# Attention scores of one head at a time, in place of two heads of two groups

## The diff under test

A step now takes one head `t_` in both branches (`a` = 0, 1), where it took two heads, one of each group, in one branch. Both score sets of a step thus read the same 64 partitions of `qkT3` and the same query slice. The steps remain eight of two sets. The scores of the first branch are issued in the first half of a step and those of the second branch in the second half, behind the value product and the transposes of that half; before, both were issued in the first half. The order of the matmuls changes too: 128 and 256 columns of one set follow each other, where the two of 128 columns came first and then the two of 256. The wait ahead of scores now asks for the row maximum of the set before the previous one. On VectorE the bias and the gate are taken by the new numbering; its operations are the same in number and size.

```diff
-            def attn_scores(w):
-
-                m, a = w // 2, w % 2
-                if w:
-                    pe.wait_ge(fx_m, 8 + 2 * w)
-                qk = [(qkT3[64 * g:64 * g + 64, m, :], qkT3[64 * g:64 * g + 64, 4 + a, :]) for g in range(2)]
-                for g, (q, k) in enumerate(qk):
-                    pe.matmul(ps[:, 2 + g, 0:P], q[:, 0:P], k[:, 0:P], start=True, stop=False, skip_group_check=True)
-                for g, (q, k) in enumerate(qk):
-                    pe.matmul(ps[:, 2 + g, P:384], q[:, P:T], k[:, 0:T], start=False, stop=True,
-                              skip_group_check=True).then_inc(fx_z, 1)
+            def attn_scores(t_, a):
+                h = t_
+                g, m, lo = h // 4, h % 4, 64 * (h // 4)
+                v = 2 * t_ + a
+                if v >= 2:
+                    pe.wait_ge(fx_m, 8 + v - 1)
+                q, k = qkT3[lo:lo + 64, m, :], qkT3[lo:lo + 64, 4 + a, :]
+                pe.matmul(ps[:, 2 + a, 0:P], q[:, 0:P], k[:, 0:P], start=True, stop=False, skip_group_check=True)
+                pe.matmul(ps[:, 2 + a, P:384], q[:, P:T], k[:, 0:T], start=False, stop=True,
+                          skip_group_check=True).then_inc(fx_z, 1)
...
-            def attn_pv(w, g):
-                m, a = w // 2, w % 2
-                pe.wait_ge(tr_free, attn_tr[2 * w + g] + 1)
-                pv(zb(PT, g), vS4[:, a, 0, g * HD:(g + 1) * HD], vS4[:, a, 1, g * HD:(g + 1) * HD], 4 * g + m,
-                   (0, 128, 256), w == 0 and g == 0).then_inc(fx_pv, 1)
...
+            def attn_pv(t_, a):
+                g = t_ // 4
+                pe.wait_ge(tr_free, attn_tr[2 * t_ + a] + 1)
+                pv(zb(PT, a), vS4[:, a, 0, g * HD:(g + 1) * HD], vS4[:, a, 1, g * HD:(g + 1) * HD], t_,
+                   (0, 128, 256), t_ == 0 and a == 0).then_inc(fx_pv, 1)
...
-                for g in range(2):
+                for a in range(2):
                     if 0 <= w - 2 < 8:
-                        attn_pv(w - 2, g)
+                        attn_pv(w - 2, a)
                     if 0 <= w - 1 < 8:
-                        attn_transposes(w - 1, g)
-                    if w < 8 and g == 0:
-                        attn_scores(w)
+                        attn_transposes(w - 1, a)
+                    if w < 8:
+                        attn_scores(w, a)
...
-                    m, a = w // 2, w % 2
-                    for g in range(2):
-                        row_max(8 + 2 * w + g, g, B[:, 4 * g + m, P:256], B[:, 4 * g + m, 0:256])
+                    for a in range(2):
+                        row_max(8 + 2 * w + a, a, B[:, w, P:256], B[:, w, 0:256])
...
```

More of the change, by code:

```diff
@@ L785, in _, with attn_transposes @@
             qk_transposes(1)
-            def attn_scores(w):
-                m, a = w // 2, w % 2
-                if w:
-                    pe.wait_ge(fx_m, 8 + 2 * w)
-                qk = [(qkT3[64 * g:64 * g + 64, m, :], qkT3[64 * g:64 * g + 64, 4 + a, :]) for g in range(2)]
-                for g, (q, k) in enumerate(qk):
-                    pe.matmul(ps[:, 2 + g, 0:P], q[:, 0:P], k[:, 0:P], start=True, stop=False, skip_group_check=True)
-                for g, (q, k) in enumerate(qk):
-                    pe.matmul(ps[:, 2 + g, P:384], q[:, P:T], k[:, 0:T], start=False, stop=True,
-                              skip_group_check=True).then_inc(fx_z, 1)
-            attn_tr = {}
-            def attn_pv(w, g):
-                m, a = w // 2, w % 2
-                pe.wait_ge(tr_free, attn_tr[2 * w + g] + 1)
-                pv(zb(PT, g), vS4[:, a, 0, g * HD:(g + 1) * HD], vS4[:, a, 1, g * HD:(g + 1) * HD], 4 * g + m,
-                   (0, 128, 256), w == 0 and g == 0).then_inc(fx_pv, 1)
-            def attn_transposes(w, g):
-                attn_tr[2 * w + g] = trs[0]
-                p_transposes(2 * w + g, g, fx_sc)
+            def attn_scores(t_, a):
[8 more added lines that the diff above has]
+                          skip_group_check=True).then_inc(fx_z, 1)
+            attn_tr = {}
+            def attn_pv(t_, a):
[3 more added lines that the diff above has]
+                   (0, 128, 256), t_ == 0 and a == 0).then_inc(fx_pv, 1)
+            def attn_transposes(t_, a):
+                attn_tr[2 * t_ + a] = trs[0]
+                p_transposes(2 * t_ + a, a, fx_sc)
             pe.wait_ge(tr_free, trs[0])
@@ L1707, in _ @@
                 if w < 8:
-                    m, a = w // 2, w % 2
-                    for g in range(2):
-                        row_max(8 + 2 * w + g, g, B[:, 4 * g + m, P:256], B[:, 4 * g + m, 0:256])
-                    for g in range(2):
-                        k = 8 + 2 * w + g
+                    for a in range(2):
+                        row_max(8 + 2 * w + a, a, B[:, w, P:256], B[:, w, 0:256])
+                    for a in range(2):
+                        k = 8 + 2 * w + a
                         dve.wait_ge(fx_p, k + 1)
[L1714 to L1717, removed]
+                        c2 = CO[:, 2 * a:2 * a + 2]
+                        link(dve.reciprocal(c2, SM[:, 16 + 2 * a:18 + 2 * a]))
+                        link(dve.tensor_tensor(c2, c2, G34[:, :, w, 1 + a], ALU.mult))
+                        p_ = zb(Pb, a)
                         dve.tensor_scalar(p_[:, 0:P], p_[:, 0:P], c2[:, 0:1], None, ALU.mult)
```

## The computation

```python
def nsa_attention(q, gates, k_cmp, v_cmp, k_slc, v_slc, k_win, v_win, rel_bias):
    ...
        ls = (jnp.einsum('bqghd,bgqkd->bghqk', qb, ks) * scale
              + bias_gh[g_ix5, h_ix5, t5_bucket(dist_s)[:, :, None]])
        p_s = masked_softmax(ls, mask_s[:, :, None])
        o_slc = jnp.einsum('bghqk,bgqkd->bqghd', p_s.astype(vs.dtype), vs)
        ...
        lw = jnp.einsum('bqghd,bkgd->bghqk', qb, kw) * scale + bias_gh[:, :, t5_bucket(dist_w)]
        p_w = masked_softmax(lw, mask_w)
        o_win = jnp.einsum('bghqk,bkgd->bqghd', p_w.astype(vw.dtype), vw)

        out = gb[..., 0:1] * o_cmp + gb[..., 1:2] * o_slc + gb[..., 2:3] * o_win
```

## Baseline

| | |
|---|---|
| median of 3 executions | 1447.13 us (1444.8 to 1447.32) |
| the profiled execution | 1447.13 us, span 1445.3 us |
| TensorE (PE) busy | 1028.2 us, 71% |
| VectorE (DVE) busy | 457.4 us, 32% |
| ScalarE (ACT) busy | 166.1 us, 11% |
| HBM traffic over the span | 348 GB/s |
| 370 to 475 us (has the changed stage) | PE 96.61 us busy, DVE 68.91, ACT 31.57, DMA share 0.48, granted clock 0.96 |
| 600 to 800 us (experts) | PE 116.62 us busy, DMA share 1.01, granted clock 0.80 |

### Its profile

One profiled execution on the slowest core, in us unless ns is written; L12 is line 12 of the kernel. 1 busy time (PEld: TensorE's weight loads), 2 busy tenths in 40 slices (PEclk: granted clock), 3 DMA queues, 4 the chain that ended last, 5 costly groups with the idle time before them and its releaser, 6 DMA issues.

```text
span 1445.3 us, 14719 instructions
## 1 busy us (share of the span) xinstructions
PE 1028.2 (71%) x5933; PEld 532.5 (37%) x5933; DVE 457.4 (32%) x932; ACT 166.1 (11%) x409; POOL 59.1 (4%) x94
## 2 busy tenths in 40 slices
PE   4999999999999986466465664665645646566366
PEld 1867688655455442122121221212212212122121
DVE  1255477443467361121120211212112112021121
ACT  1132222012233210000000000000000000000000
POOL 4000210011020000000000000000000000000000
PEclk9999999999999999788887887878868878788688
DMA  9946656656626579999999999999999999999996
GB/s 352 370 169 239 240 219 233 230 95 204 225 85 243 205 296 428 428 428 428 427 429 428 429 428 428 429 429 428 429 429 429 429 429 428 429 429 427 428 426 260
DMA packets 78638, 503.75 MB, mean 349 GB/s; under 512 B 5318, under 2 KB 10718, under 8 KB 54020
## 3 DMA queue, kind: packets, MB, share of 16 engines
q1 hardware_dynamic: 75872, 496.22, 83.8%
q0 software_dynamic: 2656, 6.93, 2.1%
q10 hardware_dynamic: 68, 0.02, 0.0%
HBM read 501.54 MB, written 1.61 MB: 348 GB/s over the span
## 4 chain that ended last, share of the span: by engine, by line
PE 50%; DMA 41%; DVE 4%; SPq 3%; issue 1%; ACT 0%; DVEq 0%
DMA flex<-in_w_dram 23%; DMA arena<-in_w_dram 14%; PE ps L542 11%; PE ps L531 10%; PE ps L1011 9%; PE ps L1036 7%; PE ps L986 3%; PE ps L1054 2%; DMA ring<-in_w_in_dram 2%; DMA ring<-in_w_ada_dram 2%; SPq L387 1%; PE ps L768 1%; SPq L393 1%; DVE arena L2009 1%; PE ps L663 1%
## 5 line engine op out<-in xcount | busy, mean ns | idle before, releaser
L1011 PE MATMUL ps<-ring,arena 128*32 128x512 f32 x1024 | 258.8, 663 | 97.2 <-DMA arena<-in_w_dram 94.6
L1011 PE MATMUL ps<-arena 128*32 128x512 f32 x768 | 258.3, 662 | 96.7 <-DMA flex<-in_w_dram 93.9
L1036 PE MATMUL ps<-arena 128*32 128x512 f32 x384 | 146.6, 733 | 67.0 <-DMA flex<-in_w_dram 66.3
L1036 PE MATMUL ps<-ring,arena 128*32 128x512 f32 x512 | 146.7, 736 | 65.4 <-DMA arena<-in_w_dram 64.6
L542 PE MATMUL ps<-ring,flex 128*128 128x512 f32 (+1 forms) x368 | 155.7, 579 | 0.4 <-ACT flex L1104 0.4
L531 PE MATMUL ps<-flex,ring 128*128 128x256 f32 x640 | 147.7, 388 | 3.1 <-DMA ring<-in_w_in_dram 2.4
L1011 PEld LDWEIGHTS ps<-ring,arena 128*32 128x32 f32 x1024 | 66.5, 121 | 176.1 <-issue 174.7
L531 PEld LDWEIGHTS ps<-flex,ring 128*128 128x128 f32 x640 | 122.1, 194 | 22.1 <-issue 3.0
L1011 PE MATMUL ps<-flex,arena 128*32 128x512 f32 x256 | 129.6, 665 | 0.0
L1011 PEld LDWEIGHTS ps<-arena 128*32 128x32 f32 x768 | 60.2, 120 | 176.4 <-issue 173.6
L2009 DVE TENSOR_TENSOR arena<-ps,grow 128x1024 f32<-128x1024 f32 x15 | 18.4, 1224 | 264.3 <-PE ps L1036 264.3
(11 more groups left out here) (385 smaller groups left out, 1022.8 us busy)
## 6 DMA issues: line engine op xcount, KB each, us to landing
ring<-in_w_dram SPq DMA_DIRECT2D x92, 2048.0 KB, 19.8
arena<-in_w_dram SPq DMA_DIRECT2D x69, 2048.0 KB, 24.0
flex<-in_w_dram SPq DMA_DIRECT2D x23, 2048.0 KB, 28.6
ring<-in_w_in_dram SPq DMA_DIRECT2D x17, 2048.0 KB, 10.2
ring<-in_w_ada_dram SPq DMA_DIRECT2D x14, 2048.0 KB, 8.3
ring<-in_w_ada_dram SPq DMA_DIRECT2D x8, 1024.0 KB, 17.9
ring<-in_w_out_dram SPq DMA_DIRECT2D x4, 2048.0 KB, 9.7
ring<-in_w_dram SPq DMA_DIRECT2D x16, 512.0 KB, 13.2
```

The lines of the kernel that those rows point to most:

```text
L1011: mm = pe.matmul(ps[32 * e:32 * e + 32, g, :], xe3[:, c, 32 * e:32 * e + 32], mslot(slots[e])[:, c * W5:(c + 1) * W5], start=c == 0, stop= ...
L1036: mm = pe.matmul(ps[32 * e:32 * e + 32, 2 + n, :], actT3[:, j, 32 * e:32 * e + 32], mslot(slots[e])[:, o:o + W5], start=j == 0, stop=j == ...
```

## Expected

The prediction took TensorE to bound this stretch. Scores add 3.4 us and hidden copy waits give back 1.7 us, a sum of +1.7 us; it forecast 1448.7 us, with a range of 1445.6 to 1451.3 us.

## Measured

Run time went up by 0.53%.

| | before | after |
|---|---|---|
| median | 1446.8 us (1444.15 to 1449.63, 9 runs) | 1453.86 us (1451.51 to 1459.56, 9 runs) |
| ratio | 1 | 1.0053, 95% interval 1.0038 to 1.0067 |
| the profiled execution, span | 1447.13 us, 1445.3 us | 1451.01 us, 1449.3 us |
| PE busy | 1028.2 us | 1033.4 us |
| DVE, ACT busy | 457.4 us, 166.1 us | 457.1 us, 166.8 us |

A forecast was written before the change was run, and what follows sets the result against it.

The forecast's parts named there:

- the sum: Whole kernel: 3.4 us added to the scores less 1.7 us of waits hidden, +1.7 us or 0.12% slower.
- the lost overlap: TensorE's score matmuls: both of a step on the same half no longer overlap, 0.43 us more in eight steps, 3.4 us.
- hidden copies: Extra transposes after a step's second transposes: second score set hides three ScalarE copy waits of 0.7 us, likely 1.7 us back.
- The shift: End of the kernel: DMA queue waits for TensorE before loading expert weights, so the stage's change arrives nearly whole.

## Review

### Why the prediction was wrong

The forecast was +1.7 us, no measurable difference; the kernel became 7.1 us slower (ratio 1.0053, 1.0038 to 1.0067), and 6.1 us slower when it was run again (1.0042). The direction of the sum was right, and so was the mechanism of its largest term, the lost overlap; but that term was half of what it had to be (3.4 us for 6.5 us), and two terms were missing (0.5 us for other changes of rows, 1.8 us from the clock). In the traces the account is 6.5 us more of scores, less 1.9 us of hidden copies, plus 0.5 us: 5.0 us in the stage, and 1.8 us behind it. The forecast of 1448.7 us is also 0.1 us below its own sum (1447.13 + 1.7 = 1448.8 us), which changes nothing.

**The main cause is the lost overlap.** Head dimension 64 fills half of TensorE's rows. Before, two score sets on different halves stood next to each other and ran wholly at the same time: 0.85 us for both. In the changed kernel each set alone takes 0.84 us. The runs single it out; the stage in them is the time from the first transposes of step 1 to the last copy of step 9, 75.04 us in the kernel before. With the old pairs of heads, but one set in each half of a step, the kernel took 1455.01 us against 1447.66 us, and its stage 79.43 us where the change has 79.42 us. With one head per step, but both sets together, it took 1454.85 us and its stage 79.55 us. Issuing all scores of the kernel before a second time added 0.65 us a step, the time of a single set, for two sets. The Trainium skill, TensorE: Matmul & The Clock Gate, section Part 3: Packing small matmuls — row/col tiling, has matmuls on different row groups run concurrently in the same array. The trace agrees, with 0.65 us for two sets on different halves and 0.65 us for one set alone.

**The step that failed: how much the pairs overlapped.** The prediction worked out 1.28 us for the four score matmuls of a step in a row, saw 0.85 us in the chain, and took the 0.43 us between them for the whole overlap; it charged 0.43 us a step. It left out that the 0.85 us might hold something besides matmul passes. It does: about 0.2 us for the change from full rows to half rows. The true reading is 0.64 us of passes, wholly overlapped, plus 0.21 us of change. The loss per step is therefore 0.64 us of overlap plus 0.2 us for a second change, 0.83 us instead of 0.43 us: 5.8 us in seven steps. In the first step no other work stands between the sets, and the loss is 0.65 us. Together this is 6.5 us, against the 3.4 us forecast. A check was at hand without any run. One set of 128 columns takes 0.21 us by the columns, yet the row for two of them showed 0.42 us, as if they did not overlap at all, while the row for 256 columns showed 0.43 us for two, a full overlap. The rows fit a full overlap behind a fixed cost better than a partial one.

**The change of rows costs on the way out too.** In three places a full-row matmul now follows scores and not transposes, and there the work takes about 0.19 us longer: the compressed branch's products took 1.90 us for 1.71 us, and two units of 16 passes 7.06 us for 6.87 us. Less some 0.1 us won in places where a short matmul no longer starts behind a wait, that is the 0.5 us that the prediction left out. The Trainium skill, TensorEngine Tiling (Array Packing), section Key Properties, says that a change of the tiling mode drains TensorE. The trace agrees in that each change costs time, 0.2 us in and 0.19 us out; that it is a drain, no run here singles out.

**The hidden copies were right.** The prediction expected the second score set to hide three waits for a ScalarE copy. Three waits of 0.63 us left the chain, 1.9 us, where 1.7 us were forecast. But what hides them, the set moved to the second half of the step, also brings the second change of rows. With one head per step and both sets together, where the waits stayed, the stage took 79.55 us for 79.42 us, so the move won almost nothing on balance.

**The shift reached the end, with a surplus.** The stage with its first step grew by 4.4 + 0.65 = 5.0 us. The prediction expected it to pass on nearly whole, since the DMA queue waits for TensorE before it loads the experts' weights. It did, and 1.5 us more came between the 32 passes of the output projection right behind the stage and the experts (44.11 us, where the two traces of before have 42.41 and 42.85 us), and about 0.3 us in the experts' part (927.9 us from their first matmul to the end, for 927.5 and 927.6 us). The sum is 6.8 us, beside 7.1 and 6.1 us measured. The surplus is a clock effect. In the two traces of the kernel before, only 1.3 and 2.1 us of the 32 passes run at half clock (1.2 GHz), and the rest of that slow stretch lies ahead of them, where TensorE mostly waits for the norm. In five traces of kernels with a stage of 79.4 to 79.6 us, 3.8 to 4.2 us of the passes run at half clock, and they take 15.9 to 16.1 us for 14.6 to 15.0 us. The rest of the surplus is of the same kind. In the changed kernel a second slow stretch, from 519.0 to 525.8 us, covers a matmul just ahead of the experts, which takes 0.70 us for 0.45 us, and nearly all of the experts' first 24 matmul records, which take 5.03 us for 4.45 us. Before, the like stretch ran from 517.5 to 520.9 us and covered only the first 3.2 us of these 24. With scores issued three times the stage was 84.18 us long, only 1.6 us of the passes ran at half clock, they took 14.78 us, and the kernel's loss (9.9 us) was about the 10.4 us of added work. So the surplus goes with the length of the stage and does not grow with the work added. It does not hang on where in the span the stage ends: the two traces of the changed kernel end it at 463.90 and 467.01 us and show the same. Why the stretch begins where it does was not settled.

**The range was too narrow.** It allowed for the spread of the times (2.5 us) but not for an error in the one size on which the sum hung; how much of the 0.85 us was overlap was an inference, and its two readings, 0.43 and 0.83 us a step, are over 3 us apart in eight steps. With the stage's 5.0 us alone, and no surplus, the time would already lie above the range (1447.1 + 5.0 = 1452.1 us, for a range up to 1451.3 us).

### What to carry to other kernels

Where the contraction fills only half of the rows, keep matmuls on the two halves next to each other; the second was free here, and a reordering for the sake of a wait elsewhere can cost more than the wait (here 6.5 us of scores lost for 1.9 us of waits won). When time on the chain is less than the sum of its passes, do not take the difference for the overlap: compare rows of two sizes, since a fixed cost shows in the small one. And a delay of a few microseconds can shift the clock's slow stretches from waits onto work, so compare landmark to landmark and not only span to span.

### What the runs showed of the hardware

- Two float32 score sets of 64 rows on different halves take 0.65 us, as one does. The code names them in the order 128, 128, 256, 256 columns, alternating between the halves; with 128 and 256 of one set first and then those of the other, a neighbouring pair took 0.93 us with its change of rows, where the alternating one took 0.92 us.
- Going from 128-row work to 64-row work costs 0.2 us of TensorE time and going back 0.19 us. In the changed kernel the pair of 128-column records takes 0.41 us behind transposes and 0.22 us behind another set on the same half.
- The granted clock at the end of the stage was at half (1.2 GHz) from 469.7 to 476.6 us before and from 474.6 to 481.5 us after, worked out from windows of 1 us, and TensorE had waited within the microseconds ahead of it (no matmul busy at 467 us before, and from 472 to 474 us after). What it costs depends on where it lies: the same 32 passes took 14.6 to 15.0 us with 1.3 to 2.1 us of them at half clock, and 15.9 to 16.1 us with 3.8 to 4.2 us.
